# Moving the group 1 value projection from the second branch's gates to the third branch's gates in an eight-core decoder layer

**Trace summary.** How to read it: one execution, slowest core, us unless ns; L and a number is a source line. 1 busy time by engine, 2 the same in 40 slices (tenths; PEclk the granted TensorE clock), 3 DMA queues, 4 the chain that set the end, 5 groups by cost and what they waited for, 6 DMA issues and landing times.

```text
span 362.0 us, 5373 instructions; the slowest of 8 cores (358.6 to 362.0 us)
## 1 busy us (share of the span) xinstructions
PE 319.3 (88%) x1824; PEld 262.5 (73%) x1824; DVE 289.9 (80%) x392; ACT 210.9 (58%) x282; POOL 231.3 (64%) x170
## 2 busy tenths in 40 slices
PE   2999789999999498899899688787999999998991
PEld 1887789978976495878788365554888876776880
DVE  2799964386314579897989899999889898999995
ACT  4886613359114766456547266555787668558561
POOL 0007321068217659397446676898899898999793
PEclk9999969999999699999969699998999999999996
DMA  7999942045567997789953336979999989999901
GB/s 173 307 314 266 325 154 80 29 123 114 112 148 185 344 335 243 234 256 328 338 181 119 109 130 234 295 225 298 325 314 316 316 310 325 309 320 328 318 4 59
DMA packets 26658, 83.65 MB, mean 231 GB/s; under 512 B 3431, under 2 KB 6759, under 8 KB 26632
## 3 DMA queue, kind: packets, MB, share of 16 engines
q1 hardware_dynamic: 26632, 83.31, 72.4%
HBM read 82.14 MB, written 1.16 MB: 230 GB/s over the span
## 4 chain that ended last, share of the span: by engine, by line
DVE 47%; PE 23%; DMA 11%; issue 7%; ACT 7%; SPq 3%; ACTq 0%; DVEq 0%
DVE w_lo L943 28%; DMA dist_scratch<-dist_sb 7%; ACT w_hi L1408 4%; PE banks L504 4%; PE banks L505 3%; PE banks L506 3%; DVE sqacc L980 2%; DMA x_raw<-in_xT 2%; PE banks L775 2%; DMA w_raw<-in_w 2%; DVE features L994 2%; SPq L358 2%; DVE late L1276 1%; DVE bias L1128 1%; DVE tail L1360 1%
## 5 line engine op out<-in xcount | busy, mean ns | idle before, releaser
L391 POOL TENSOR_TENSOR w_lo<-w_raw,w_hi 128x384 fp32r<-128x384 f32 x140 | 209.4, 1522 | 116.1 <-ACT w_hi L1408 115.9
L943 DVE TENSOR_TENSOR w_lo<-w_raw,w_hi 128x640 fp32r<-128x640 f32 x140 | 178.1, 1305 | 36.5 <-ACT w_hi L1408 35.0
L1408 ACT ACTIVATE w_hi<-w_raw 128x1024 fp32r<-128x1024 f32 x140 | 141.8, 1055 | 51.4 <-DMA w_raw<-in_w 24.8
L504 PE MATMUL banks<-w_hi,features 128*128 128x512 f32 (+1 forms) x296 | 111.1, 375 | 10.3 <-DVE w_lo L943 8.4
L505 PE MATMUL banks<-w_lo,features 128*128 128x512 f32 (+1 forms) x296 | 105.0, 355 | 0.0
L506 PE MATMUL banks<-w_hi,features 128*128 128x512 f32 (+1 forms) x296 | 104.9, 354 | 0.0
L504 PEld LDWEIGHTS banks<-w_hi,features 128*128 128x128 f32 x296 | 56.2, 190 | 34.0 <-issue 16.4
L506 PEld LDWEIGHTS banks<-w_hi,features 128*128 128x128 f32 x296 | 56.2, 190 | 8.2
L505 PEld LDWEIGHTS banks<-w_lo,features 128*128 128x128 f32 x296 | 56.4, 191 | 4.9
L497 PE MATMUL banks<-features,w_hi 128*128 128x320 f32 (+2 forms) x80 | 26.5, 331 | 4.9 <-POOL w_lo L391 4.9
L498 PE MATMUL banks<-features,w_lo 128*128 128x320 f32 (+2 forms) x80 | 26.1, 326 | 0.0
(11 more groups left out here) (234 smaller groups left out, 427.8 us busy)
## 6 DMA issues: line engine op xcount, KB each, us to landing
w_raw<-in_w SPq DMA_DIRECT2D x140, 512.0 KB, 5.7
x_raw<-in_xT SPq DMA_DIRECT2D x7, 512.0 KB, 10.0
w_raw<-in_w SPq DMA_DIRECT2D x8, 128.0 KB, 8.7
dist_scratch<-dist_sb SPq DMA_DIRECT2D x3, 208.0 KB
x_raw<-in_xT SPq DMA_DIRECT2D x2, 256.0 KB, 4.0
bias<-dist_scratch SPq DMA_DIRECT2D x4, 128.0 KB, 3.8
bias<-dist_scratch SPq DMA_DIRECT2D x8, 64.0 KB, 4.4
tail<-in_x_own SPq DMA_DIRECT2D x1, 512.0 KB, 7.5
```

The source lines that it names most:

```text
L391: pool.tensor_tensor(w_lo[:, s, c], w_raw[:, raw, c], w_hi[:, s, c].bitcast(F32), ALU.subtract).then_inc(w_lo_pool, 1)
L504: pe.matmul(dst, act(0), w_hi[:, s, c], start=first, stop=False)
L943: dve.tensor_tensor(w_lo[:, s, c], w_raw[:, raw, c], w_hi[:, s, c].bitcast(F32), ALU.subtract).then_inc(w_lo_dve, 1)
L1408: act.activation(w_hi[:, s, :], w_raw[:, raw, :], ACT.Copy).then_inc(w_hi_done, 1)
```

**Timings so far.**

| what | value |
| --- | --- |
| time, median of 3 runs | 364.74 us (363.28 to 366.56) |
| the profiled execution's own time | 364.06 us |
| its span on the slowest core | 362.0 us (cores: 358.6 to 362.0) |
| TensorE busy | 319.3 us, 88% of the span |
| VectorE busy | 289.9 us, 80% |
| GpSimd busy | 231.3 us, 64% |
| ScalarE busy | 210.9 us, 58% |
| 16 DMA engines, share of the weight queue | 72.4%, 83.31 MB |
| largest lines of the chain that ended last | VectorE low parts 28%, the write of the distance rows 7% |

**Computes.**

```python
h = rmsnorm(x, norm_mix_g[l])
z = h @ w_in[l]
a_u, a_v, b_b, b_c, b_x, c_q, c_k, c_v, d_z, gates = jnp.split(z, split_at, axis=-1)
...
y_c = dilated_mixture(c_q, c_k, c_v, rel_bias) @ w_c_out[l]   # three groups, mixed by softmax denominators
...
g = jax.nn.sigmoid(gates).reshape(B, S, N_BRANCH, D_MODEL)
merged = (g[:, :, 0] * y_a + g[:, :, 1] * y_b + g[:, :, 2] * y_c + g[:, :, 3] * y_d)
x = x + merged @ w_o[l]
h2 = rmsnorm(x, norm_ff_g[l])
x = x + jnp.square(jax.nn.relu(h2 @ w_ff1[l])) @ w_ff2[l]
```

**Change tried.** The two V1 units and their stage move from between V2T_3 and G1_0 to between PV2 and G2_1. The turning (V1T_0 to V1T_2) moves from between G1_0 and G1_1 to behind G2_1. The order in which the units are stored and loaded follows the list of stages, so that the V1 units are now loaded behind V0. The units in front of K0 become G1_0 16 to 19 and G1_1 20 to 23, and K0 begins at 24. PSUM banks of V1 and V1T are renumbered, and the points at which the queue and GpSimd do the small loads and memsets move from the end of V0 to the end of V1. No arithmetic, transfer or shape is changed.

```diff
-MARKS += [*gate_parts(0, 0), "V2T_0", "V2T_1", *gate_parts(0, 1), "V2T_2", "V2T_3", "V1.0", "V1", *gate_parts(1, 0),
-          "V1T_0", "V1T_1", "V1T_2", *gate_parts(1, 1),
-          "K0.0", "K0", *parts("Q_0", 2), *parts("Q_1", 2), "stats", *gate_parts(2, 0), "qT", "PT2", "V0", "PV2", *gate_parts(2, 1),
+MARKS += [*gate_parts(0, 0), "V2T_0", "V2T_1", *gate_parts(0, 1), "V2T_2", "V2T_3", *gate_parts(1, 0), *gate_parts(1, 1),
+          "K0.0", "K0", *parts("Q_0", 2), *parts("Q_1", 2), "stats", *gate_parts(2, 0), "qT", "PT2", "V0", "PV2", "V1.0", "V1", *gate_parts(2, 1), "V1T_0", "V1T_1", "V1T_2",
...
@@ queue @@
-            raws(U["K0", 0], U["V0", 0] + SLOTS + RAW_SLOTS)
-            reached(sp, "V0")
+            raws(U["K0", 0], U["V1", 0] + SLOTS + RAW_SLOTS)
+            reached(sp, "V1")
...
-            raws(U["V0", 0] + SLOTS + RAW_SLOTS, U["G2_1", 0] + SLOTS + RAW_SLOTS)
+            raws(U["V1", 0] + SLOTS + RAW_SLOTS, U["G2_1", 0] + SLOTS + RAW_SLOTS)
@@ gpsimd @@
-            lows(SLOTS, U["V0", 0] + SLOTS + 1)
-            reached(pool, "V0")
+            lows(SLOTS, U["V1", 0] + SLOTS + 1)
+            reached(pool, "V1")
...
@@ tensor @@
-            for blk, name in enumerate(parts("V1", 2)):
-                values1(blk, name)
-
             gate(1, 0)
-            pe.wait_ge(v1T_set, 4)
-            values_turned("V1T_0", 5, v1T, (0, 1))
-            values_turned("V1T_1", 6, v1T, (2, 3))
-            values_turned("V1T_2", 7, v1T, (4,))
             gate(1, 1)
...
             done(mm, "PV2")
+            for blk, name in enumerate(parts("V1", 2)):
+                values1(blk, name)
             gate(2, 1)
+            pe.wait_ge(v1T_set, 4)
+            values_turned("V1T_0", 6, v1T, (0, 1))
+            values_turned("V1T_1", 7, v1T, (2, 3))
+            values_turned("V1T_2", 8, v1T, (4,))
```

More of the change, by code:

```diff
@@ L417, in _ @@
                 link(pool.memset(sums, 0.0))
-            lows(U["V0", 0] + SLOTS + 1, U["D", 1] + SLOTS + 1)
+            lows(U["V1", 0] + SLOTS + 1, U["D", 1] + SLOTS + 1)
             pool.wait_ge(near_ready, 1)
@@ L716, in _ @@
             done(mm, "PT2")
-            values("V0", "V0", [R_BEFORE, R_OWN], 8)
+            values("V0", "V0", [R_BEFORE, R_OWN], 5)
             pe.wait_ge(pt2_set, 1)
@@ L1092, in scaled_values1 @@
                 dve.tensor_tensor(v1T[:, blk, K1_TOKENS - P:], bank(BANK[f"V1_{blk}1"])[:, P:2 * P], rs_b[:, own], ALU.mult).then_inc(v1T_set, 1)
[L1094 to L1097, removed]
             refill(*gate_parts(1, 0))
@@ L1148, in _ @@
             dve.tensor_copy(o2[:], bank(BANK["PV2"], WIDTH)).then_inc(o2_set, 1)
+            for blk, mark in enumerate(parts("V1", 2)):
+                reached(dve, mark)
+                scaled_values1(blk)
+                refill(mark)
             refill(*gate_parts(2, 1))
@@ L1503, in _ @@
             values("V2T_3", v2[:, 6:8, :], (R_V2 + 6, R_V2 + 7))
-            refill(*parts("V1", 2))
             gate(1, 0)
-            values("V1T_0", v1[:, 0:2, :], (None, None))
-            values("V1T_1", v1[:, 2:4, :], (None, None))
-            values("V1T_2", v1[:, 4:5, :], (None,))
             gate(1, 1)
@@ L1522, in _ @@
             refill("V0")
+            refill(*parts("V1", 2))
             gate(2, 1)
+            values("V1T_0", v1[:, 0:2, :], (None, None))
+            values("V1T_1", v1[:, 2:4, :], (None, None))
+            values("V1T_2", v1[:, 4:5, :], (None,))
             def numerators(h):
```

**After the run.** The kernel now needs 4.1% more time.

The changed kernel is slower: its time is 1.0406 times that of the kernel before (95% interval 1.0341 to 1.0472). With 364.15 us before, the median of four runs, that makes 378.9 us. Its four executions took 377.35, 382.70, 383.46 and 385.21 us; the ratio leaves out the two longest, in each of which four cores ran at a granted clock of 0.80 to 0.88, but keeps the profiled one, 382.70 us, although two of its cores (6 and 7) ran at 0.89. The one execution with all cores at 0.94 or more took 377.35 us, which is 13.2 us more than before, so up to 1.6 us of the ratio's 14.8 us may come from that lower clock.

What follows compares the result with a forecast made beforehand. The kernel was taken as bound around the change by one transfer, the 26.40 us write of the distance rows, not by an engine. Sum: 364.7 + 14.5 - 1.5 - 1 - 1 = 375.7 us, range 371.5 to 379.5.

Steps and rivals of the forecast that it cites:

- The gap stays, and stays empty: Ahead of K0: branch 1 gates start some 14.5 us earlier, stall until about 106 us; K0 not much before 119 us.
- V1's price at the new place: Between PV2 and G2_1, where TensorE has no idle time: V1's 14.5 us come back in full.
- What was to be won: Savings set against V1's 14.5 us: 1.5 us for V1T copies, 1 us ahead of the bias loads, 1 us of later waits.
- the ScalarE copies: V1T copies no longer on ScalarE between the landing of K0's first unit and the next unit: 1.46 us, taken as 1.5.
- an earlier landing of K0's unit: Two weight units fewer ahead of the bias loads in the queue: an estimated 1 us won.
- later waits: Full weight rings behind V1 at its new place: an estimated 1 us of waits saved.
- The rival, V1 filling waits of a VectorE-bound stage: Behind V0, V1 fills VectorE and weight-load waits and the write ends sooner: about 365 us; chance within 1% 0.05.

**Why the prediction was right, and where its terms were off.**

**The main cause.** At its old place V1, the value projection of group 1, ran in a gap that a transfer makes, and its 14 us of TensorE time cost nothing; at its new place they cost nearly all they take. The three writes of the distance rows take about 26 us (26.40 us before), the weight units issued behind them came only after they had ended (105.71 us before, 104.99 us after, on core 2), and the bias loads wait for them. Two pairs of runs show it. With three quarters of V1's matmuls left out (10.6 us of work), the kernel before took 1.0002 times its own time, and the changed kernel fell from 1.0406 to 1.0112 of it, 10.7 us (8.5 us from its one execution with all cores at a granted clock of 0.94 or more). And with the write and its wait left out of both kernels, the place of V1 moved the time by 1.8 us (355.95 and 357.76 us), not by the 14.8 us that it is worth with them.

The profiles show the same core by core. The first column is when ScalarE began to round the first K0 unit, which ends the gap; the second is the time from there to the end of the core's span.

| kernel | first K0 unit rounded at, us | from there to the end, us (median) |
| --- | --- | --- |
| before | 116.59 to 119.44 | 241.9 to 244.1 (242.2) |
| before, three quarters of V1's matmuls left out | 116.49 to 119.85 | 241.8 to 244.0 (242.3) |
| changed, cores 0 to 5 (clock 0.95 to 0.96) | 112.56 to 116.92 | 255.1 to 256.8 (256.5) |
| changed, cores 6 and 7 (clock 0.89) | 116.01 and 119.79 | 261.6 and 260.7 |
| changed, three quarters of V1's matmuls left out | 112.33 to 118.64 | 246.3 to 248.5 (246.6) |
| changed, V1's amount of other matmuls put into the gap | 113.06 to 118.67 | 255.5 to 258.2 (256.9) |

Behind the gap the changed kernel is 14.3 us longer, and 9.9 us of that go when 10.6 us of V1 are left out.

**The gap stays, and stays empty: right, with two sizes off.** It was said that the gates of branch 1 would start some 14.5 us earlier and stall for units 21 to 23 until about 106 us, and that K0 couldn't start much before 119 us. On core 2 the gates started 11.5 us earlier (91.45 us instead of 102.92), since they now waited 2.73 us for a copy on ScalarE. Units 21 to 23 were rounded at 104.99, 107.58 and 109.69 us and K0's first at 116.92 us. V1's amount of other matmuls put into the gap of the changed kernel left its time at 377.8 us, so that it had room for all of them.

Why the write is slow can be read but was not tested. Between 98 and 104 us on core 2 of the changed kernel, when little else is moved, the DMA share is 0.23 and 35 GB/s are moved:

```profile
98.00:104.00 6.00, 2.24 (x10) 0.92 0.23 35
```

(Columns: stretch, length, TensorE busy, granted clock, DMA share, GB/s.) The Trainium skill, "DMA: Bandwidth & Descriptors", in the section on why a DMA increments its semaphore by 16, says that a transfer is spread over the largest number of engines, up to 16, that divides its slowest dimension on both sides. The write's slowest dimension is the 4 heads, and the share near a quarter agrees with it. That the later units wait because their shares on those engines queue behind the write is argued: no run here moved the write to more engines.

**V1's price at the new place: right, one term missing.** It was put at 14.5 us. The matmuls start from 151.7 to 165.6 us, so V1 takes about 14 us. Left out of the sum was the turning of V1, ten transposes. In the kernel before they ran at 109.4 to 110.4 us, ahead of the wait for K0; now they stand between G2_1 and the first scores, and in core 2's chain of waits they take 1.09 us:

```profile
171.70 1.09 PE banks L657 x10
```

**What was to be won: less than was said.** The sum took off 1.5 us for the ScalarE copies, 1 us for an earlier landing of K0's unit and 1 us of later waits. V1 and its transposes are about 15.1 us of moved work (14 us and 1.1 us), and behind the gap the kernel is 14.3 us longer. So about 0.8 us was won there, not the 2.5 us put down for copies and waits. Core 2 shows where: its weighted sum of group 2 starts at 150.6 us instead of 152.7, its first scores at 172.7 instead of 159.5, and its first softmax numerators at 175.34 instead of 163.54:

```profile
175.34 1.20 ACT L1527 ACTIVATE late<-banks,neg_max 128x512 f32<-128x512 f32 x1 [0.60 <-DVE neg_max L1155]
```

The wait in brackets was 2.26 us before. VectorE answers sooner; that this comes from the rows of low parts that it did during V1 is argued. Of the 13.2 us by which the scores are later, 11.8 are left at the numerators, and core 2's span ends 11.6 us later.

The earlier landing depends on the core. On core 2 it was 2.5 us (119.44 to 116.92 us), over cores 0 to 5 the first K0 unit came at 112.56 to 116.92 us, and on core 7 at 119.79 us:

```profile
119.79 1.06 ACT L1406 ACTIVATE w_hi<-w_raw 128x1024 fp32r<-128x1024 f32 x1 [7.48 <-DMA w_raw<-in_w]
```

The spans follow the landing: on cores 0 to 5 they spread from 368.2 to 373.6 us, while the time behind the landing spreads by only 1.7 us. The metric is the slowest core. With three quarters of V1's matmuls left out, and with the gap filled by other matmuls, the changed kernel's slowest core got its K0 unit at 118.64 and 118.67 us. If that holds for the execution of 377.35 us too, whose slowest core had a span of 375.2 us, the slowest core won 0.8 us by the landing (an estimate: 119.44 less 118.67). Then the sum is 14 + 1.1 - 0.8 - 0.8 = 13.5 us, where 13.2 were measured and 11 forecast. The terms that were off are the transposes, left out, and the copies and later waits, put at 2.5 us for about 0.8. The mechanism and the largest term were right, and these small terms made the forecast too low. Why the landings spread more than before is not settled.

The rest of the way to the ratio's 378.9 us goes with the profiled execution, where cores 6 and 7 ran V1 and the next gates at a lower clock. Core 7 had 0.81 where it had 1.00 in that stretch before, and its time behind the landing was 4 us longer than that of cores 0 to 5:

```profile
150.00:180.00 30.00, 30.00 (x231) 27.73 (x230) 15.42 (x25) 11.04 (x16) 12.69 (x13) 0.81 0.49 161
```

**The rival, V1 filling waits of a VectorE-bound stage, with a time of about 365 us: wrong.** In the kernel before TensorE was busy 19.04 of 20 us from 150 to 170 us, so there were few waits to fill, and the 15.1 us of moved work cost 14.3 us. Without the write the place of V1 matters by only 1.8 us, but not because V1 fills waits: TensorE of the kernel before is then busy for all of 88 to 122 us, so V1 has no gap to lie in at the old place either.

**What to carry to other kernels.**

Before moving work, find out what it runs under: a stage that looks full of TensorE work may cost nothing, because it covers a transfer, and the sign is that the engine behind it (here ScalarE, 14 us idle on a weight load) waits for the same transfer on both sides of it. Work that needs few bytes for its time belongs under such a wait; moved away it leaves the gap empty and costs its time at the new place. Count what moves with it too: the transposes here took 1.1 us, more than was won behind the gap. And for the slowest of several cores take an earlier landing from the core on which it comes last: one core won 2.5 us by it, the slowest an estimated 0.8.

**What the runs showed of the hardware.**

TensorE's granted clock fell behind a wait of 2.73 us, when the engine was already at work again. In the changed kernel G1_0 follows V2T_3 at once and waits for the copies of a PSUM bank that V1 had given time for. TensorE of core 2:

```profile
91.45 0.50 PE L503 MATMUL banks<-w_hi,features 128*128 128x512 f32 x1 [2.73 <-ACT v L1452]
...
92.49 0.40 PE L504 MATMUL banks<-w_lo,features 128*128 128x512 f32 x1
...
93.46 0.63 PE L504 MATMUL banks<-w_lo,features 128*128 128x512 f32 x1
...
96.83 0.39 PE L504 MATMUL banks<-w_lo,features 128*128 128x512 f32 x1
```

The matmuls are at full clock up to 92.7 us, at the lower level (1.2 GHz, 0.63 us each, one every 0.43 us) from 93.0 to 96.0 us (granted clock 0.50), though the engine was by then busy without a break, and at full clock (2.4 GHz, 0.39 us) again from 96.4 us. The Trainium skill, "TensorE: Matmul & The Clock Gate", Part 1, says that the throttled state is the default and that activity releases it; the rows agree in that the full clock came back while the engine was busy. Without the wait the clock didn't fall: in the kernel before, where V1 follows V2T_3, TensorE is busy for all of 88 to 100 us with a granted clock of 1.00, and so it is from 88 to 104 us in the changed kernel with other matmuls put into the gap.
